# A one-core decoder step: the samples' outer products of keys and values in one pass over 96 stacked rows

## The chip, the cores and the metric

The kernel runs on one core of one Trainium2 chip. The metric is the device time of one launch in microseconds (us). Below, PE is TensorE, DVE is VectorE, ACT is ScalarE, POOL is GpSimd and SP is the engine whose queue loads the weights.

## The reference, cut to what matters

One decoder layer runs over 512 prompt tokens and 8 sample tokens (one new token for each of 8 sequences). Its linear attention (GLA) has 4 heads with keys of 128 and values of 256 numbers. Every sample carries a 128 x 256 state for each head, and gets one step of the recurrence:

```
S_t = diag(a_t) S_{t-1} + k_t^T v_t,   o_t = q_t S_t
GLA_HEADS = 4,  GLA_HK = 128,  GLA_HV = 256,  DEC_BATCH = 8
s_new = exp(b_last)[..., None] * s + einsum('bhsk,bhsv->bhkv', kc * exp(b_last - bc), vc)
```

For the samples this is, in each head, 8 outer products of a 128-vector with a 256-vector. All data is float32.

## The kernel before, in words

**Units.** The work of PE is a row of units. A unit is one 128-column slab of a weight matrix times the activations of all 520 tokens (512 prompt tokens, then 8 samples): 8 k-tiles x 3 products x 2 halves of 260 columns = 48 matmuls. The three products come from splitting float32 into a high part in fp32r and a low part, hi*hi + hi*lo + lo*hi. ACT makes the high part of the weights (`w_hi`), DVE the low part (`w_lo`). `step(n)` on ACT and on DVE waits until unit n is done and then makes the part for unit n+2. PE starts a unit only when its `w_lo` is there and its PSUM bank has been read.

**Queues.** Each engine works through its own instructions strictly in the order in which the code writes them, and semaphores order the engines among each other. No planner is involved. The stages that the change touches are `v` (8 units, in a loop of two turns over four units) and `gates` (24 units, 6 for each of the 4 heads, `s` = 0 to 5).

**Stage `v`.** After the third and the fourth unit of a turn (`c` = 2 and 3) PE runs `v_transposes` (calls e = 0 and e = 1): it turns two 128-row tiles of v into token-major form in PSUM (`pg`, banks 0 and 1), and the 8 sample columns into 8 rows of bank 2. ACT copies both out, into `vtok` and `vs`. The next call of `v_transposes` waits for the semaphore `s_v`, since it writes the same banks. DVE meanwhile makes `w_lo` and runs the taps of a depthwise convolution (`conv_taps`, line 2069), 6 or 8 instructions between two `w_lo`.

**Stage `gates`, head h.** After unit s=1, `k_transposes` puts the keys of the prompt into `pg` bank 2 and those of the samples into 8 rows of bank 3. ACT copies them to `KTK` and `ks8`. DVE spreads `ks8` over a block-diagonal `km` of 8 x (8 x 128) (line 2246). After unit s=2, `chunk_states` computes four products for the prompt into banks 2 and 3 (line 1059), followed by two `gram` products (line 1043). After units s=3 and s=4, `sample_outer` computes four of the eight outer products (line 1073) as plain float32 matmuls over 8 rows, between two `gram`s. After s=5 follow `sample_o_rows` (line 1083), in which eight matmuls with 32-column weights go to four groups of columns of the array, two more `gram`s and `prompt_o` (line 1103), which waits for DVE's last `merge` (line 2194).

**The tile x.** `vs` and `km` lie over 8 rows of the residual tile `x`. POOL spills those rows to DRAM before (`x_rows_d`, line 573) and brings them back afterwards (line 593), ahead of the `out` stage, which adds to `x` (line 1808).

Of the kernel before, what the change touches and what calls it, by code (L numbers as in the profile page):

```python
# [18 lines left out]
F32 = mybir.dt.float32  # L19
# [7 lines left out]
P = 128  # L27
D = 1024
# [36 lines left out]
NADA = 88  # L65
CG = 32
(SH1, SC1, GT1, SH2, SC2, GT2, SH3, SC3, GT3, SHF, SCF) = range(11)

# [77 lines left out]
def decoder_step(nc, a, o):  # L146
# [3 lines left out]
    with ExitStack() as ctx:  # L150
# [22 lines left out]
        h_lo = sb("h_lo", [P, KT, N], F32R)  # L173
        x = sb("x", [P, KT, N])
        BF = 2 * KT * N
# [60 lines left out]
        hs = sb("hs", [P, KT, NS])  # L236
        ks8 = sb("ks8", [NS, DK])
        tsum, troot, tw = (sb(f"token_{n}", [P, 5]) for n in ("sums", "root", "work"))
# [3 lines left out]

        x_rows = x[0:NS, 0:4, :].rearrange("p a n -> p (a n)")
        vs, km = x_rows[:, 0:D], x_rows[:, D:2 * D].rearrange("p (b n) -> p b n", b=NS)
        x_rows_d = nc.dram_tensor("x_rows_d", [NS, 4 * N], F32, kind="Internal").ap()
        ysrow, shf_rows, shf_s, shf_p = (d[0:p, 2 * j:2 * j + 2, :].rearrange("p a n -> p (a n)")[:, 0:D]
# [99 lines left out]

        s_vt, s_v = sem("v_transposed"), sem("vtok_ready")
        s_gt = sem("r_tanh_ready")
# [128 lines left out]
        def _(pool):  # L477
# [55 lines left out]
            for r in range(2):  # L533
                nc.gpsimd.affine_select(out=sel_o[:, r, :], in_=sel_o[:, r, :], compare_op=ALU.not_equal, fill=1.0,
                                        base=-4 * r, pattern=[[-CG - 1, 4]], channel_multiplier=1).then_inc(s_const, 1)
            assert n + 5 == CONSTS
            with pool.Fori(0, (LATE0 - ADA0) // 2) as i:
                for j in range(2):
                    ada_load(Lin(ADA0 + j, 2, i), w_ada, i * 512 + 256 * (ADA0 + j))
# [51 lines left out]
            pool.wait_ge(s_oe, 2 * HEADS)  # L591
            pool.wait_ge(s_xsp, 16)
            pool.dma_start(x_rows, x_rows_d).then_inc(s_xr, 16)
            for j in range(4):
# [5 lines left out]
            pool.wait_ge(s_os, HEADS)  # L600
            pool.dma_start(t_gg, back[2]).then_inc(s_gr["gg"], 16)
            pool.wait_ge(s_done, at["out"])
            late_load(4)
# [9 lines left out]
        def _(pe):  # L613
# [401 lines left out]
            def v_transposes(i, k, e):  # L1015

                for p in range(2):
                    pe.wait_ge(s_evac[p], Lin(at["v"] + 4 * k + 2 * e, 4, i).half().value(add=1))
                if i is not None or e:
                    pe.wait_ge(s_v, Lin(2 * k + e, 2, i).value())  # L1020
                for t in range(2):
                    for c in range(NC):
                        q = c * DV + t * P
                        nc.tensor.transpose(pg[:, q // 512, q % 512:q % 512 + P],
                                            sg[:, 2 * e + t, c * CH:(c + 1) * CH], ident[:])
                    last = nc.tensor.transpose(pg[0:NS, 2, t * P:(t + 1) * P], sg[:, 2 * e + t, NP:N], ident[:])
                last.then_inc(s_vt, 1)
# [19 lines left out]
            def k_transposes(h):  # L1047

                pe.wait_ge(s_gm, h.value(10, MIX["k"]))
                for c in range(NC):  # L1050
                    nc.tensor.transpose(pg[:, 2, c * CH:(c + 1) * CH], M_[:, 0, c * CH:(c + 1) * CH], ident[:])
                nc.tensor.transpose(pg[0:NS, 3, 0:DK], M_[:, 0, NP:N], ident[:]).then_inc(s_kt, 1)

            def chunk_states(h):

                pe.wait_ge(s_kr, h.value(2, 2))
                pe.wait_ge(s_gk, h.value(1, 1))
                for c in range(NC):
# [131 lines left out]
        def _(act):  # L1190
# [290 lines left out]
            with act.Fori(0, 2) as i:  # L1481
                for c in range(4):
# [7 lines left out]
                    if c >= 2:  # L1490
# [4 lines left out]
                                       pg[:, 0:2, :].rearrange("p a (c n) -> p (a c) n", c=2))  # L1495
                        nc.scalar.copy(vs[:, bass.ds(f, DV)], pg[0:NS, 2, 0:DV]).then_inc(s_v, 1)

# [27 lines left out]
            for hh in range(HEADS):  # L1525
                i, h = hh // 2, Lin(hh)
                for s in range(6):
# [8 lines left out]
                    if s == 1:  # L1536
                        act.wait_ge(s_kt, h.value(1, 1))
                        nc.scalar.copy(KTK, pg[:, 2, :].rearrange("p (c n) -> p c n", c=NC)).then_inc(s_kr, 1)
                        nc.scalar.copy(ks8[:], pg[0:NS, 3, 0:DK]).then_inc(s_kr, 1)
                        af(q8[:, 0:NS], tile(qk, h.value(2), NP, N), ACT.Copy).then_inc(s_q8, 1)  # L1540
                        exp(h, 2)
                        exp(h, 3)
# [98 lines left out]
        def _(dve):  # L1641
# [514 lines left out]
            with dve.Fori(0, 2) as i:  # L2156
                conv.loop(i, 28)
                for c in range(4):
                    step(Lin(at["v"] + c, 4, i))
                    for pair, at_0, per, j in ((1, 19, 6, 0), (2, 1, 8, 1)):  # L2160
                        conv_taps(pair, i * per + (at_0 + sum(t[j] for t in TAPS_V[:c])), TAPS_V[c][j])
            conv.end(2)
            conv_first(3)
# [50 lines left out]

            assert sum(TAPS_AT) == 14 + TAPS - 1
            for hh in range(HEADS):
                h = Lin(hh)
                for s in range(6):
# [19 lines left out]
                    if s == 1:  # L2238
# [6 lines left out]
                        dve.wait_ge(s_kr, h.value(2, 2))  # L2245
                        V.tensor_tensor(km, ks8[:].unsqueeze(1).to_broadcast([NS, NS, DK]),
                                        ident[0:NS, 0:NS].unsqueeze(2).to_broadcast([NS, NS, DK]),
                                        ALU.mult).then_inc(s_km, 1)
# [205 lines left out]
```

## Time and profile before

| what | value |
|---|---|
| time, median of 3 runs | 1457.17 us (1456.42 to 1457.93) |
| the profiled execution's own time | 1457.89 us |
| its span, first to last instruction | 1456.3 us |
| PE busy | 1406.0 us (97%) |
| DVE busy | 968.0 us (66%) |
| ACT busy | 539.2 us (37%) |
| POOL busy | 76.7 us (5%) |
| mean granted clock of PE | 0.987 |

Busy times are sums over instructions of one profiled execution. The span is shorter than the execution's own time by 1.6 us, which lie ahead of the first and behind the last instruction. The granted clock is the share of TensorE's full 2.4 GHz that the chip let it have. 0.5 is 1.2 GHz.

### The profile page before, as it was taken

How to read it: one execution, taken by the hardware profiler on the slowest of the kernel's cores; microseconds unless marked ns; L12 is line 12 of the kernel's file. 1: busy time of each engine (PE TensorE's matmuls, PEld its weight loads, DVE VectorE, ACT ScalarE, POOL GpSimd, SP SyncE). 2: the span in 40 equal slices, each digit the busy share in tenths (PEclk: the TensorE clock that was granted, in tenths of full speed). 3: DMA queues.
4: the chain of work that ended last, by engine and by line, in shares of the span. 5: the costliest groups of instructions: out<-in, count | busy, mean ns of one | idle time of the engine just before them, and what ended most of it. 6: DMA issues, size and time to landing. Idle time of an engine off the chain costs nothing.

```text
span 1456.3 us, 28769 instructions
## 1 busy us (share of the span) xinstructions
PE 1406.0 (97%) x11810; PEld 1361.6 (94%) x11810; DVE 968.0 (66%) x1675; ACT 539.2 (37%) x797; POOL 76.7 (5%) x114
## 2 busy tenths in 40 slices
PE   6999999999998999999999998999989999999996
PEld 5899999999997999999999997999989999999996
DVE  6446675357546588999888896765555676556745
ACT  5423343224436223534333237422352344324433
POOL 6100000010001000000000000000000000000000
PEclk9999999999999999999999999999999999999998
DMA  9754646454263223222424443525312333223221
GB/s 321 236 168 148 206 145 203 145 165 145 94 204 120 86 86 92 87 87 85 146 92 149 139 156 126 176 87 181 112 54 80 95 107 114 87 87 117 88 87 60
DMA packets 132541, 188.02 MB, mean 129 GB/s; under 512 B 4637, under 2 KB 112561, under 8 KB 132402
## 3 DMA queue, kind: packets, MB, share of 16 engines
q1 hardware_dynamic: 111388, 112.54, 24.4%
q0 software_dynamic: 16976, 65.40, 13.4%
q10 hardware_dynamic: 4070, 8.57, 1.6%
q8 instruction: 77, 1.26, 0.4%
q14 instruction: 30, 0.25, 0.1%
HBM read 173.00 MB, written 14.45 MB: 129 GB/s over the span
## 4 chain that ended last, share of the span: by engine, by line
PE 85%; DVE 8%; ACT 2%; DMA 2%; issue 1%; POOL 0%; DVEq 0%; ACTq 0%; POOLq 0%
PE pu L634 49%; PE pu L810 13%; PE pu L799 10%; PE pu L650 3%; PE pg L671 2%; PE pg L1043 2%; DMA work<-in_w_ada 1%; DVE w_lo L1653 1%; PE pg L1073 1%; ACT w_hi L1200 1%; PE pg L708 1%; PE pg L701 1%; PE pg L1103 1%; DVE work L2194 1%; DMA raw_a<-in_w_ada 1%
## 5 line engine op out<-in xcount | busy, mean ns | idle before, releaser
L1653 DVE TENSOR_TENSOR w_lo<-raw,w_hi 128x1024 fp32r<-128x1024 f32 x152 | 186.0, 1225 | 271.3 <-ACT w_hi L1200 271.0
L1200 ACT CAST w_hi<-raw 128x1024 fp32r<-128x1024 f32 x152 | 158.8, 1046 | 416.3 <-PE pu L634 373.8
L634 PE MATMUL pu<-h_hi,w_hi 128*128 128x260 f32 x1408 | 288.0, 286 | 1.9 <-DVE w_lo L1653 1.5
L634 PE MATMUL pu<-h_hi,w_lo 128*128 128x260 f32 x1408 | 284.1, 283 | 0.0
L634 PE MATMUL pu<-h_lo,w_hi 128*128 128x260 f32 x1408 | 283.6, 283 | 0.0
L634 PEld LDWEIGHTS pu<-h_hi,w_hi 128*128 128x128 f32 x1408 | 217.5, 189 | 4.0 <-DVE w_lo L1653 1.6
L634 PEld LDWEIGHTS pu<-h_hi,w_lo 128*128 128x128 f32 x1408 | 217.5, 189 | 0.0
L634 PEld LDWEIGHTS pu<-h_lo,w_hi 128*128 128x128 f32 x1408 | 217.3, 189 | 0.0
L2069 DVE SCALAR_TENSOR_TENSOR d<-u,cw,d 128x512 f32<-128x512 f32 x240 | 162.7, 744 | 0.0
L634 PE MATMUL pu<-f_hi,w_hi 128*128 128x260 f32 x704 | 143.1, 284 | 0.9 <-DVE f_lo L2010 0.9
L634 PE MATMUL pu<-f_hi,w_lo 128*128 128x260 f32 x704 | 141.8, 283 | 0.0
L634 PE MATMUL pu<-f_lo,w_hi 128*128 128x260 f32 x704 | 141.3, 282 | 0.0
L1319 ACT CAST w_hi<-raw 128x512 fp32r<-128x512 f32 x112 | 69.0, 620 | 123.8 <-PE pu L799 70.9
L634 PEld LDWEIGHTS pu<-f_hi,w_hi 128*128 128x128 f32 x704 | 108.3, 188 | 3.1 <-issue 1.9
L634 PEld LDWEIGHTS pu<-f_hi,w_lo 128*128 128x128 f32 x704 | 108.4, 188 | 0.0
L634 PEld LDWEIGHTS pu<-f_lo,w_hi 128*128 128x128 f32 x704 | 108.3, 188 | 0.0
L810 PE MATMUL pu<-h_hi,w_hi 128*128 128x260 f32 x512 | 103.5, 283 | 0.0
L810 PE MATMUL pu<-h_hi,w_lo 128*128 128x260 f32 x512 | 102.9, 282 | 0.0
L810 PE MATMUL pu<-h_lo,w_hi 128*128 128x260 f32 x512 | 102.8, 282 | 0.0
L1938 DVE TENSOR_TENSOR w_lo<-raw,w_hi 128x512 fp32r<-128x512 f32 x112 | 77.2, 692 | 19.6 <-ACT w_hi L1319 17.7
L810 PEld LDWEIGHTS pu<-h_lo,w_hi 128*128 128x128 f32 x512 | 78.8, 188 | 0.0
L810 PEld LDWEIGHTS pu<-h_hi,w_lo 128*128 128x128 f32 x512 | 78.7, 188 | 0.0
(344 smaller groups left out, 2394.2 us busy)
## 6 DMA issues: line engine op xcount, KB each, us to landing
raw_a<-in_w_ada POOLq DMA_DIRECT2D x30, 1024.0 KB, 7.9
raw<-in_w_in SPq DMA_DIRECT2D x28, 1024.0 KB, 5.2
raw<-in_ffn_up SPq DMA_DIRECT2D x22, 1024.0 KB, 5.3
raw<-in_ffn_gate SPq DMA_DIRECT2D x21, 1024.0 KB, 5.3
raw<-in_ffn_down SPq DMA_DIRECT2D x16, 1024.0 KB, 5.1
gates_d<-sg ACTq DMA_DIRECT2D x24, 260.0 KB, 2.1
raw<-in_ffn_down SPq DMA_DIRECT2D x8, 768.0 KB, 4.4
work<-gates_d POOLq DMA_DIRECT2D x2, 2080.0 KB, 8.8
```

The source lines that it names most:

```text
L634: last = mm(pu[p][:, e, 0:HALF], w[p][:, k, :], m[:, k, e * HALF:(e + 1) * HALF], start=(k == 0 and j == 0), stop=(k == k_tiles - 1 and j ...
L650: last = mm(pu[p][:, e, 0:HALF], w[p][:, k, :], m[:, k, e * HALF:(e + 1) * HALF], start=(k == 0 and j == 0), stop=(k == KT - 1 and j == 2))
L671: last = mm(pg[CG * g:CG * (g + 1), bank, c:c + 256], c_f[:, k, :], src[:, k, :], start=(k < 4), stop=(k >= 4), tile_position=(0, CG * g))
L701: last = mm(pg[:, slot, 10 * e:10 * e + 10], rows_a[:, slot, e * P:(e + 1) * P], sel[:], start=True, stop=True)
L799: last = mm(bank, w_block(w, j)[:, k, :], m[:, k, :], start=(k == 0 and n == 0), stop=(k == 3 and n == 2))
L810: last = mm(pu[p][:, e, 0:HALF], w_block(w, j + half)[:, k, :], m[:, 4 * half + k, e * HALF:(e + 1) * HALF], start=(half == 0 and k == 0 a ...
L1043: last = mm(pg[:, l % 2, c * CH:(c + 1) * CH], m, m if rhs is None else rhs[:, c * CH:(c + 1) * CH], start=True, stop=True)
L1200: nc.scalar.copy(w_hi[p][:], raw[:, slot, :, p * P:(p + 1) * P]).then_inc(s_hi, 1)
L1319: nc.scalar.copy(w_block(w_hi, j), src).then_inc(s_bhi, 1)
L1653: V.tensor_tensor(w_lo[p][:], raw[:, slot, :, p * P:(p + 1) * P], w_hi[p][:].bitcast(F32), ALU.subtract).then_inc(s_lo, 1)
L1938: V.tensor_tensor(w_block(w_lo, j), src, w_block(w_hi, j).bitcast(F32), ALU.subtract).then_inc(s_blo, 1)
L2069: conv.mark(V.scalar_tensor_tensor(d[:, t, 0:NP], flat(u[:, t:t + 1, bass.ds(tap + s, NP)]), cw[:, bass.ds((tap + s) * KT + t, 1)], d[:, t ...
```

## The change

The high and low parts of the samples' keys and values are stacked on three groups of 32 rows (rows 24 to 31 of each group are the samples), so that one fp32r matmul over 96 rows gives k_hi v_hi + k_hi v_lo + k_lo v_hi.

- PE: the transposes of the 8 sample columns become three ordinary float32 matmuls each, which take 32 columns as weights and the identity as moving data, and write to three groups of columns (`tile_position`). `sample_outer` keeps its calls, but its operands are fp32r on 96 rows.
- DVE: it subtracts to get the low part of v (32 x 256, in place behind the taps of units c = 2 and 3 of stage `v`) and of k (32 x 128, ahead of `km`, and `km` waits for it). `km` becomes 96 x 1024.
- Semaphores: `s_v`, for which `v_transposes` waits, is now set by DVE's subtraction instead of by ACT. `chunk_states` now waits for `s_km` too.
- POOL: four small instructions build the selector `sel_k` at the start. The spill and the restore of the rows of `x` grow from 8 to 96 rows, and the restore is issued behind the two reloads of gates instead of ahead of them.

```diff
+K3 = 3 * CG
-        x = sb("x", [P, KT, N])
+        kv, x = overlay(("kv", [P, 2, D], F32R), ("x", [P, KT, N], F32))
-        ks8 = sb("ks8", [NS, DK])
+        k3 = sb("k3", [K3, DK], F32R)
+        sel_k = sb("sel_k", [K3, NS])
-        x_rows = x[0:NS, 0:4, :].rearrange("p a n -> p (a n)")
-        vs, km = x_rows[:, 0:D], x_rows[:, D:2 * D].rearrange("p (b n) -> p b n", b=NS)
+        x_rows = x[0:K3, 0:4, :].rearrange("p a n -> p (a n)")
+        vs, km = kv[0:K3, 0, :], kv[0:K3, 1, :].rearrange("p (b n) -> p b n", b=NS)
...
+            nc.gpsimd.memset(sel_k[:], 0.0).then_inc(s_const, 1)
+            for j in range(3):
+                pool.wait_ge(s_const, CONSTS + 1 + j)
+                nc.gpsimd.affine_select(out=sel_k[:], in_=sel_k[:], compare_op=ALU.not_equal, fill=1.0,
+                                        base=-CG * j - (CG - NS), pattern=[[-1, NS]], channel_multiplier=1
+                                        ).then_inc(s_const, 1)
...
-            pool.wait_ge(s_xsp, 16)
-            pool.dma_start(x_rows, x_rows_d).then_inc(s_xr, 16)
...
             pool.dma_start(t_gg, back[2]).then_inc(s_gr["gg"], 16)
+            pool.wait_ge(s_xsp, 16)
+            pool.dma_start(x_rows, x_rows_d).then_inc(s_xr, 16)
...
-                    last = nc.tensor.transpose(pg[0:NS, 2, t * P:(t + 1) * P], sg[:, 2 * e + t, NP:N], ident[:])
+                    for g in range(3):
+                        last = mm(pg[CG * g:CG * (g + 1), 2, t * P:(t + 1) * P], sg[:, 2 * e + t, N - CG:N], ident[:],
+                                  start=True, stop=True, tile_position=(0, CG * g))
...
-                nc.tensor.transpose(pg[0:NS, 3, 0:DK], M_[:, 0, NP:N], ident[:]).then_inc(s_kt, 1)
+                for g in range(3):
+                    last = mm(pg[CG * g:CG * (g + 1), 3, 0:DK], M_[:, 0, N - CG:N], ident[:],
+                              start=True, stop=True, tile_position=(0, CG * g))
+                last.then_inc(s_kt, 1)
 
             def chunk_states(h):
 
                 pe.wait_ge(s_kr, h.value(2, 2))
+                pe.wait_ge(s_km, h.value(1, 1))
                 pe.wait_ge(s_gk, h.value(1, 1))
...
-                        nc.scalar.copy(vs[:, bass.ds(f, DV)], pg[0:NS, 2, 0:DV]).then_inc(s_v, 1)
+                        nc.scalar.copy(vs[:, bass.ds(f, DV)], pg[0:K3, 2, 0:DV]).then_inc(s_vh, 1)
...
-                        nc.scalar.copy(ks8[:], pg[0:NS, 3, 0:DK]).then_inc(s_kr, 1)
+                        nc.scalar.copy(k3[:], pg[0:K3, 3, 0:DK]).then_inc(s_kr, 1)
...
+                    if c >= 2:
+                        dve.wait_ge(s_vh, i * 2 + (c - 1))
+                        lo = vs[CG:2 * CG, bass.ds(i * 512 + 256 * (c - 2), DV)]
+                        V.tensor_tensor(lo, pg[CG:2 * CG, 2, 0:DV], lo.bitcast(F32), ALU.subtract).then_inc(s_v, 1)
...
+            dve.wait_ge(s_const, CONSTS + 4)
...
-                        V.tensor_tensor(km, ks8[:].unsqueeze(1).to_broadcast([NS, NS, DK]),
-                                        ident[0:NS, 0:NS].unsqueeze(2).to_broadcast([NS, NS, DK]),
+                        lo = k3[2 * CG:K3, :]
+                        chain.link(V.tensor_tensor(lo, pg[2 * CG:K3, 3, 0:DK], lo.bitcast(F32), ALU.subtract))
+                        V.tensor_tensor(km, k3[:].bitcast(F32).unsqueeze(1).to_broadcast([K3, NS, DK]),
+                                        sel_k[:].unsqueeze(2).to_broadcast([K3, NS, DK]),
                                         ALU.mult).then_inc(s_km, 1)
```

The first place is DVE's queue in stage `v`, at the end of the body of c = 2, behind its last tap (the names are those of the tiles, and the semaphores that an instruction waits for stand in brackets). Before:

```order
L2069 ISA [waits conv_step]
L2069 SCALAR_TENSOR_TENSOR d<-u,cw,d 128x512
L1652 REGISTER_ALU [waits raw0_loaded,unit_done]
L1653 TENSOR_TENSOR w_lo<-raw,w_hi 128x1024 [waits w_hi_ready]
L106 REGISTER_ALU
```

After the change, at the same place:

```order
L2083 ISA [waits conv_step]
L2083 SCALAR_TENSOR_TENSOR d<-u,cw,d 128x512
L2177 ISA
L2179 ISA [waits vtok_read_by_act]
L2179 TENSOR_TENSOR kv<-pg,kv 32x256
L1666 REGISTER_ALU [waits raw0_loaded,unit_done]
L1667 TENSOR_TENSOR w_lo<-raw,w_hi 128x1024 [waits w_hi_ready]
```

What moved: a subtraction that reads PSUM stands behind the taps and ahead of the next `w_lo`, and it is what now sets `vtok_ready` (`s_v`).

The second place is DVE's queue in a head of stage `gates`, unit s=1, where the masked keys are made. Before:

```order
L2174 TENSOR_TENSOR work<-lb 128x32x8 [waits gla_mix_ready]
L2175 TENSOR_TENSOR work<-lb 128x32x8
L2246 TENSOR_TENSOR x<-ks,ident 8x1024 [waits gla_k_read]
L2069 SCALAR_TENSOR_TENSOR d<-u,cw,d 128x512 [waits conv_step] x2
L1653 TENSOR_TENSOR w_lo<-raw,w_hi 128x1024 [waits w_hi_ready,raw0_loaded,unit_done]
```

After the change:

```order
L2192 TENSOR_TENSOR work<-lb 128x32x8 [waits gla_mix_ready]
L2193 TENSOR_TENSOR work<-lb 128x32x8
L2266 TENSOR_TENSOR k<-pg,k 32x128 [waits gla_k_read]
L2267 TENSOR_TENSOR kv<-k,sel_k 96x1024 [waits dve_step]
L2083 SCALAR_TENSOR_TENSOR d<-u,cw,d 128x512 [waits conv_step] x2
```

What moved: one instruction more stands ahead of the masked keys, and these wait for its end.

The third place is PE's queue in the same head, behind unit s=2, where `chunk_states` begins. Before:

```order
L634 MATMUL pu<-h_hi,w_lo 128x260 x2
L1059 MATMUL pg<-work 128x256 [waits gla_v_head_ready,gla_k_read]
L1059 MATMUL pg<-work 128x256 x3
L1043 MATMUL pg<-work 128x128 [waits gla_mix_ready]
L1043 MATMUL pg<-work 128x128 x3
```

After the change:

```order
L642 MATMUL pu<-h_hi,w_lo 128x260 x2
L1073 MATMUL pg<-work 128x256 [waits gla_v_head_ready,sample_k_masked,gla_k_read]
L1073 MATMUL pg<-work 128x256 x3
L1053 MATMUL pg<-work 128x128 [waits gla_mix_ready]
L1053 MATMUL pg<-work 128x128 x3
```

What moved: no instruction has another place, but the first product of `chunk_states` waits for `sample_k_masked` (`s_km`), for which before only the `gram` ahead of `sample_outer` waited, one unit later.

## Rows read from the trace of the kernel before

**Rows 1.** The page: busy time of each engine.

```profile
PE 1406.0 (97%) x11810; PEld 1361.6 (94%) x11810; DVE 968.0 (66%) x1675; ACT 539.2 (37%) x797; POOL 76.7 (5%) x114
```

**Rows 2.** The page: chain that ended last, shares by engine.

```profile
PE 85%; DVE 8%; ACT 2%; DMA 2%; issue 1%; POOL 0%; DVEq 0%; ACTq 0%; POOLq 0%
```

**Rows 3.** Timeline of PE, head 0: start, us, what; a float32 matmul counts x2.

```profile
690.33 1.99 PE L1073 MATMUL pg<-x 8*128 8x256 f32 x8
692.24 1.16 PE L1043 MATMUL pg<-work 128*128 128x128 f32 x8
...
693.48 0.40 PE L634 MATMUL pu<-h_lo,w_hi 128*128 128x260 f32 x2
693.72 0.40 PE L634 MATMUL pu<-h_hi,w_lo 128*128 128x260 f32 x2
```

**Rows 4.** Timeline of PE, stage v: calls e=0 and e=1 of v_transposes.

```profile
627.29 0.27 PE L1026 MATMUL pg<-ident,sg 128*8 128x128 f32 x1
627.40 0.60 PE L1024 MATMUL pg<-ident,sg 128*128 128x128 f32 x4
...
634.61 0.63 PE L1024 MATMUL pg<-ident,sg 128*128 128x128 f32 x4 [0.73 <-issue]
...
660.71 0.63 PE L1024 MATMUL pg<-ident,sg 128*128 128x128 f32 x4 [0.73 <-issue]
```

**Rows 5.** Timeline of PE, head 0: eight matmuls in four groups of columns.

```profile
708.92 1.07 PE L1083 MATMUL pg<-work,q 128*32 128x256 f32 x16
```

**Rows 6.** Timeline of DVE, stage v: taps behind units c=2, and w_lo.

```profile
631.00 5.45 DVE L2069 SCALAR_TENSOR_TENSOR d<-u,cw,d 128x512 f32<-128x512 f32 x8
636.37 1.22 DVE L1653 TENSOR_TENSOR w_lo<-raw,w_hi 128x1024 fp32r<-128x1024 f32 x1
...
655.56 5.38 DVE L2069 SCALAR_TENSOR_TENSOR d<-u,cw,d 128x512 f32<-128x512 f32 x8
```

**Rows 7.** Timeline of PE, heads 0 and 1: chunk_states, and unit s=5.

```profile
679.61 1.89 PE L1059 MATMUL pg<-work 128*128 128x256 f32 x8
...
703.02 0.48 PE L634 MATMUL pu<-h_hi,w_hi 128*128 128x260 f32 x2
...
734.92 1.89 PE L1059 MATMUL pg<-work 128*128 128x256 f32 x8
...
757.67 0.48 PE L634 MATMUL pu<-h_hi,w_hi 128*128 128x260 f32 x2
```

**Rows 8.** Timeline of DVE, heads 0 and 1: the masked keys.

```profile
681.65 1.21 DVE L2246 TENSOR_TENSOR x<-ks,ident 8x1024 f32<-8x1024 f32 x1
...
735.43 1.21 DVE L2246 TENSOR_TENSOR x<-ks,ident 8x1024 f32<-8x1024 f32 x1
```

**Rows 9.** Waits of PE, whole span: us in total, times, longest us.

```profile
PE pu L650 <- DVE h_lo L1800: 6.6, 2, 3.3
...
PE pg L1103 <- DVE work L2194: 3.4, 3, 1.1
```

**Rows 10.** Windows: busy (x) by engine, then PE clock, DMA share, GB/s.

```profile
455.00:460.00 5.00, 4.84 (x28) 4.87 (x29) 4.65 (x8) 4.54 (x7) 0.00 (x0) 0.66 0.53 219
...
824.00:828.00 4.00, 3.96 (x22) 3.96 (x23) 4.00 (x7) 0.00 (x0) 0.40 (x1) 0.62 1.06 391
...
1060.00:1064.00 4.00, 2.96 (x14) 2.99 (x15) 3.66 (x8) 3.66 (x7) 0.00 (x0) 0.57 0.00 0
```

**Rows 11.** Timeline of DVE, end of head 3: the last merges.

```profile
878.71 1.61 DVE L2194 COPY_PREDICATED work<-masks,pg 128x512 f32<-128x512 uint16 x2
```

**Rows 12.** Timeline of PE, end of head 3: prompt_o.

```profile
880.38 0.71 PE L1103 MATMUL pg<-work 128*128 128x128 f32 x4
```

**Rows 13.** Timeline of POOL: a load at the start, the last reload of gates.

```profile
42.34 1.78 POOL L483 DMA_DIRECT2D raw_a<-in_w_ada  x2 [4.42 <-PE pg L671]
...
933.45 0.88 POOL L601 DMA_DIRECT2D work<-gates_d  x1 [21.89 <-PE pg L1158]
```

**Rows 14.** Timeline of DVE: first addition to x in stage out.

```profile
1012.84 0.48 DVE L1808 SCALAR_TENSOR_TENSOR x<-pu,mod,x 128x260 f32<-128x260 f32 x1
```

More of the change, by code:

```diff
@@ L241, in decoder_step @@
         wa = sb("wa", [P, KT, CG])
-        x_rows = x[0:NS, 0:4, :].rearrange("p a n -> p (a n)")
-        vs, km = x_rows[:, 0:D], x_rows[:, D:2 * D].rearrange("p (b n) -> p b n", b=NS)
-        x_rows_d = nc.dram_tensor("x_rows_d", [NS, 4 * N], F32, kind="Internal").ap()
+        x_rows = x[0:K3, 0:4, :].rearrange("p a n -> p (a n)")
+        vs, km = kv[0:K3, 0, :], kv[0:K3, 1, :].rearrange("p (b n) -> p b n", b=NS)
+        x_rows_d = nc.dram_tensor("x_rows_d", [K3, 4 * N], F32, kind="Internal").ap()
         ysrow, shf_rows, shf_s, shf_p = (d[0:p, 2 * j:2 * j + 2, :].rearrange("p a n -> p (a n)")[:, 0:D]
@@ L345, in decoder_step @@
         s_l, s_b = sem("log1p_ready"), sem("b_ready")
-        s_vt, s_v = sem("v_transposed"), sem("vtok_ready")
+        s_vt, s_vh, s_v = sem("v_transposed"), sem("vtok_read_by_act"), sem("vtok_ready")
         s_gt = sem("r_tanh_ready")
```

## The prediction, made before the change was run

> **What bounds the kernel now.** I read the page first. PE is busy for 97% of the span and DVE for 66% [rows 1], and the chain of work that ended last lies on PE for 85% and on DVE for 8% [rows 2]. So what PE no longer does shortens the kernel nearly one for one, and so does a wait put into PE's queue lengthen it. The share of DVE is a mean: in stages `v` and `gates` it runs close behind PE, so I read the timelines of both engines side by side there. In the rows the reader is to compare the time at which DVE reaches an instruction with the time at which PE would now have to wait for it.
>
> **Outer products.** Four of them take from 690.33 to 692.24, 1.91 us, as plain float32 over 8 rows. An fp32r matmul of 260 columns in a unit takes 0.12 us: two of them start 0.24 us apart [rows 3]. An outer product has 256 columns, and becomes one such matmul. Four take 0.48 us, so each of the 8 calls saves 1.43 us, 11.4 us in all. That is the gain on offer. No row shows an fp32r matmul over 96 rows, but those of the units span 128 rows, and the plain ones over 8 rows are no faster for it. Bounds for one are 0.12 us, and 0.48 us if nothing is saved. I take 0.12.
>
> **Sample transposes.** One transpose of 8 columns costs 0.11 us (627.29 to 627.40) [rows 4]. Three ordinary float32 matmuls in three groups of columns take its place. The nearest row is the eight matmuls of 256 columns in four groups, 1.07 us [rows 5]. In proportion, three of 128 columns would take 0.2 us. One behind the other they would take 0.87 us, as a float32 matmul of 128 columns takes 0.29 us (1.16 us for four) [rows 3]. I take 0.35 us, nearer to the former because that row shows the groups running side by side, with something for start and end. Each call of `v_transposes` has two such places and grows by a = 0.5 us (0.2 to 1.5). There are four calls. In a head there is one place more, 0.24 us.
>
> The Trainium skill, TensorEngine Tiling (Array Packing), Key Properties, speaks against this edit: a change of tiling mode drains TensorE. Each place changes the mode twice. If a drain cost the 0.27 us that a short matmul shows from start to end [rows 4], a would be near 1.0 us and stage `v` would lose 5.3 us instead of the 4.0 us below.
>
> **The wait in stage `v`.** The transposes e=1 wait for `s_v`. ACT used to set it early. Now DVE sets it, behind the 8 taps of c=2. DVE ends those taps at 636.37 [rows 6], and nothing ahead of them changes: DVE is working off a backlog there. The subtraction reads 256 columns. By columns it is a quarter of a `w_lo` of 1.22 us [rows 6], 0.3 us, and with a fixed start 0.4 us. With 0.1 us for the semaphore PE can go on at 636.9. It was ready at 634.61 [rows 4], so it waits 2.3 us. The growth of e=0 lies inside this wait, that of e=1 does not: 2.3 + 0.5 = 2.8 us late.
>
> In the second turn DVE has caught up and starts from PE's own units, so both shift by 2.8. Before the shift the taps end at 655.56 + 5.3 = 660.9 [rows 6], with the subtraction and the semaphore 661.4. PE would begin e=1 at 660.71 [rows 4], plus 0.5 for the longer e=0. It waits 0.2 us. The second turn so adds 0.5 + 0.2 + 0.5 = 1.2 us. Stage `v`: 4.0 us longer (3.4 with a = 0.2, 6.8 with a = 1.5). Behind the waiting transposes stand the next units, and ACT's copies wait for the transposes.
>
> **The wait in the heads.** `chunk_states` waits for the masked keys, which DVE begins at 681.65 in head 0 and at 735.43 in head 1 [rows 8], for 1.21 us over the same 1024 columns. A subtraction of 128 columns and the wait for its end go ahead of it: by columns 0.15 us at least, I take 0.3 us (up to 0.5). With the 0.1 us of the semaphore PE can begin `chunk_states` at 683.26 instead of 679.61, and at 737.04 instead of 734.92 [rows 7]: waits of 3.65 and 2.12 us. The longer key transposes lie inside them. Heads 2 and 3 repeat heads 0 and 1 to within 0.05 us; in heads 0 and 2 DVE also multiplies gates in these units, which makes it later.
>
> From `chunk_states` to unit s=5 head 0 takes 23.41 us and head 1 22.75 us [rows 7]. The 0.66 us between them are places where PE waits for DVE's merges in head 0. After the new wait PE comes later to those and no longer waits. Each head saves 2 x 1.43 = 2.86 us of work. Head 0: 22.75 - 2.86 + 3.65 = 23.54 us, 0.1 us longer. Head 1: 22.75 - 2.86 + 2.12 = 22.01 us, 0.7 us shorter. Head 2 like head 0. In head 3 the end is set by DVE: its last merges end at 878.71 + 1.61 = 880.32 [rows 11], and `prompt_o` starts at 880.38 [rows 12]. DVE is not sooner there, so the gain of head 3 is 0. The heads: 0.1 - 0.7 + 0.1 + 0 = 0.5 us shorter. So of 11.4 us nearly all goes back into the wait.
>
> **The clock.** PE waited 3.3 us twice for `h_lo` [rows 9]. Both times the granted clock fell to its lower level (0.5, that is 1.2 GHz) right after: the windows that follow have means of 0.66 and 0.57 [rows 10]. It waited 1.1 us three times at `prompt_o` [rows 9], and one of them was followed by a fall (0.62) [rows 10]. A fall costs (1 - 0.66) x 5 = 1.7, (1 - 0.57) x 4 = 1.7 or (1 - 0.62) x 4 = 1.5 us of PE's work. The new waits of 3.65 us in heads 0 and 2 are longer than those that were followed by a fall both times, and DVE has the slack not to hide it. I count two falls at 1.65, 3.3 us. The shorter new waits (2.3, and 2.1 twice) may bring some more, and a fall of now may go.
>
> **What costs nothing.** POOL's four small instructions stand ahead of a load for which POOL already waits 4.4 us [rows 13]. The restore of 96 rows (0.8 MB instead of 0.07) is issued behind the reload at 933.45 [rows 13] and needed at 1012.84 [rows 14]. If that cover of some 70 us were gone, the transfer would cost a few us. The spill is as long ahead of stage `v`.
>
> **Sum.** 4.0 - 0.5 + 3.3 = 6.8 us longer. The profiled execution took 1457.89 us, 1.6 more than its span and 0.7 more than the median of 1457.17. I forecast 1464.0 against that median.
>
> **Rivals.**
> *The waits are there, but the clock holds.* Then 3.5 us remain: 1460.7. For it: two of three waits of 1.1 us passed without a fall. Against it: no wait of 3.3 us did.
> *More of both.* Falls after all five new waits (8.3 us) give 1469.0. With the column groups one behind the other (2.8 us) it is 1471.8.
> *The new waits are covered, and the kernel gets faster.* This needs DVE to reach the masked keys before PE has finished unit s=2. PE would then lose only the added matmuls, 4 x 0.5 + 4 x 0.24 = 3.0 us, and save 3 x 2.86 = 8.6 us: 5.6 us shorter, 1451.6. It decides once waits and falls together cost less than 5.6 us. I count 2.5 + 3.65 x 2 + 2.12 = 11.9 us of waits alone. Against it: in both heads DVE begins the masked keys only after PE has begun `chunk_states` [rows 7, 8]. For it: a gain of 1 us in DVE's queue would be worth one in each of three heads.
> *The one pass is no faster.* If a matmul over 96 rows took the 0.48 us of before, the three heads would keep 8.6 us more: 1472.6.
>
> **How the numbers follow.** Two falls, give or take one: 0.50. The clock holds: 0.17. More of both: 0.16. Covered: 0.12. One pass no faster: 0.05. The likeliest gives 1464.0. The range of 1459.5 to 1470.0 takes in the first two and most of the third, and leaves out some 0.2. The own range of the likeliest is 1461.5 to 1466.5. A change of under 0.2% (2.9 us) is about what a measurement of this kernel can't tell from none: the case in which the clock holds lies just above that bound, and I give it half of its chance. Faster 0.12, within 0.2% 0.10, slower 0.78.
>
> **What would show it.** The outer products at 0.48 us for four; PE waiting some 2.3 us for a DVE subtraction at the first e=1 and hardly at the second; PE waiting about 3.6, 2.1, 3.6 and 2.1 us for the masked keys; granted clocks under 1 behind two or more of these. Wrong would make it a DVE queue that is earlier or later against PE than now, or column groups that don't run side by side.

## The result and the profile after

The kernel became slower: 1465.26 us median of 5 runs (1461.67 to 1468.34), beside 1457.54 us (1456.42 to 1459.29) for the kernel before, 5 runs too. The ratio is 1.0049, with a 95% interval of 1.0037 to 1.0062: by it the kernel is 7.1 us longer, 5.4 to 9.0 (the two medians alone differ by 7.7). The forecast was 1464.0 us, slower. The profiled execution of the changed kernel took 1461.67 us, the shortest of the five, so its trace shows less of the loss than the median does. A second trace, of a long execution, is below (e6).

The page of the changed kernel, busy time, against [rows 1]:

```profile
PE 1397.4 (96%) x11838; PEld 1353.3 (93%) x11838; DVE 971.4 (67%) x1683; ACT 540.1 (37%) x797; POOL 77.4 (5%) x118
```

PE works 8.6 us less and the launch is 3.8 us longer (1461.67 against 1457.89): PE now stands for longer. Its waits over the whole span (us in total, times, longest), to be held against [rows 9]:

```profile
PE pg L1073 <- issue: 10.2, 4, 3.3
...
PE pg L1117 <- DVE work L2212: 4.6, 4, 1.2
...
PE pg L1032 <- DVE kv L2179: 2.4, 1, 2.4
```

Two of them are new: 10.2 us in four waits at the first product of `chunk_states` (L1073), and 2.4 us at `v_transposes` (L1032). "Issue" at L1073 hides a semaphore: DVE's timeline in head 0 shows what came just before.

```profile
688.48 0.29 DVE L2266 TENSOR_TENSOR k<-pg,k 32x128 fp32r<-32x128 f32 x1
688.80 1.22 DVE L2267 TENSOR_TENSOR kv<-k,sel_k 96x1024 fp32r<-96x1024 f32 x1
```

The masked keys end at 690.02, and PE goes on at 690.12. In PE's timeline (heads 0 to 3, with the idle time in brackets) `chunk_states` waits 3.25, 1.66, 3.25 and 2.02 us, and between two `gram`s stand the outer products as one pass:

```profile
690.12 1.97 PE L1073 MATMUL pg<-work 128*128 128x256 f32 x8 [3.25 <-issue]
...
699.48 1.05 PE L1053 MATMUL pg<-work 128*128 128x128 f32 x8
700.29 0.72 PE L1087 MATMUL pg<-kv 96*128 96x256 f32 x4
700.85 1.06 PE L1053 MATMUL pg<-work 128*128 128x128 f32 x8
701.66 0.48 PE L642 MATMUL pu<-h_hi,w_hi 128*128 128x260 f32 x2
...
743.85 1.97 PE L1073 MATMUL pg<-work 128*128 128x256 f32 x8 [1.66 <-issue]
...
799.23 1.96 PE L1073 MATMUL pg<-work 128*128 128x256 f32 x8 [3.25 <-issue]
...
853.27 1.97 PE L1073 MATMUL pg<-work 128*128 128x256 f32 x8 [2.02 <-issue]
```

Four outer products now take 0.56 us (700.29 to 700.85) where [rows 3] have 1.91. The `gram`s on both sides take less too. From the `gram` ahead to the unit behind, a call takes 2.18 us now, and took 3.82 in the kernel before:

```profile
753.85 1.05 PE L1043 MATMUL pg<-work 128*128 128x128 f32 x8
```

The unit behind it started at 757.67 [rows 7]; now the same goes from 699.48 to 701.66. So a call saves 1.64 us, of which 1.35 lie in the outer products themselves.

Stage `v`, PE's timeline, to be held against [rows 4]:

```profile
626.99 0.60 PE L1032 MATMUL pg<-ident,sg 128*128 128x128 f32 x4
627.51 0.42 PE L1035 MATMUL pg<-ident,sg 128*32 128x128 f32 x6
627.87 0.66 PE L1032 MATMUL pg<-ident,sg 128*128 128x128 f32 x4
628.45 0.42 PE L1035 MATMUL pg<-ident,sg 128*32 128x128 f32 x6
628.80 0.51 PE L642 MATMUL pu<-h_hi,w_hi 128*128 128x260 f32 x2
...
637.18 0.88 PE L1032 MATMUL pg<-ident,sg 128*128 128x128 f32 x4 [2.37 <-DVE kv L2179]
...
640.19 0.78 PE L642 MATMUL pu<-h_hi,w_hi 128*128 128x260 f32 x2
...
666.44 0.63 PE L1032 MATMUL pg<-ident,sg 128*128 128x128 f32 x4 [0.73 <-ACT sg L1501]
```

And DVE's timeline at the same places, against [rows 6]:

```profile
631.12 5.47 DVE L2083 SCALAR_TENSOR_TENSOR d<-u,cw,d 128x512 f32<-128x512 f32 x8
636.61 0.42 DVE L2179 TENSOR_TENSOR kv<-pg,kv 32x256 f32 x1
```

The subtraction stands behind eight taps and ends at 637.03, and PE follows at 637.18. From 637.18 to 640.19 the same call that took 1.81 us at 626.99 takes 3.01 us: the granted clock had fallen to 1.2 GHz. The windows of the changed kernel (busy by engine, then PE clock, DMA share, GB/s) show this fall, and none after the 3.25 us waits of heads 0 and 2:

```profile
636.00:641.00 5.00, 3.82 (x24) 2.42 (x25) 4.94 (x8) 0.97 (x2) 0.00 (x0) 0.66 0.25 76
689.00:697.00 8.00, 6.88 (x52) 6.70 (x53) 7.86 (x15) 1.54 (x3) 0.58 (x1) 1.00 0.27 97
796.00:800.00 4.00, 0.77 (x4) 0.72 (x5) 3.90 (x9) 2.69 (x4) 0.00 (x0) 1.00 0.79 279
```

From 800 us to the end of head 3 the granted clock stays at 1.00 as well.

For a balance that leaves the start of the launch out, I take the stretch from the first `v_transposes` to the `prompt_o` of head 3. Before it is 253.52 us (626.86 to 880.38, its end in [rows 12]), after 257.74 us (626.99 to 884.73): 4.2 us longer, with one fall of the clock in either, worth 1.7 us in both (granted clock 0.72 over 824 to 830 us before, and over 636 to 642 us now). Of the 4.2, stage `v` gives 4.8 (2.4 for the wait and 3 x 0.8 for the longer transposes, see below) and the heads give back 0.6.

```profile
884.73 0.71 PE L1117 MATMUL pg<-work 128*128 128x128 f32 x4 [1.22 <-DVE work L2212]
```

### The profile page after: what moved, and what is told of

Read it like the earlier page. It is cut to its first block, busy times and chain, and to the rows that moved or that the text cites. A ratio compares the mean times of both kernels' runs of the same rounds, so it can differ in the third digit from the quotient of the medians.

```text
span 1460.0 us, 28848 instructions
## 1 busy us (share of the span) xinstructions
PE 1397.4 (96%) x11838; PEld 1353.3 (93%) x11838; DVE 971.4 (67%) x1683; ACT 540.1 (37%) x797; POOL 77.4 (5%) x118
## 4 chain that ended last, share of the span: by engine, by line
PE 86%; DVE 7%; issue 2%; DMA 2%; ACT 2%; DVEq 0%; POOL 0%; ACTq 0%; POOLq 0%
PE pu L642 50%; PE pu L818 13%; PE pu L807 10%; PE pu L658 3%; PE pg L679 2%; PE pg L1053 2%; DMA work<-in_w_ada 1%; DVE w_lo L1667 1%; DVE d L2083 1%; PE pg L716 1%; PE pg L709 1%; DMA raw_a<-in_w_ada 1%; ACT w_hi L1214 1%; PE pg L1117 1%; PE pg L1073 1%
```

## The experiments

All ratios are to the kernel before on the same chip, with 95% intervals. "Falls" are stretches with a granted clock of 0.5 that the one trace of a kernel has between 600 and 890 us; the last column counts them. The kernel before has one there, the changed one has one.

| run | kernel | median us (lowest to highest, runs) | ratio | falls |
|---|---|---|---|---|
| e1 | k early | 1458.05 (1455.12 to 1462.38, 12) | 0.9999 [0.9988, 1.0010] | 2 |
| e2 | v early | 1460.00 (1458.29 to 1464.58, 12) | 1.0019 [1.0008, 1.0031] | 0 |
| e3 | both early | 1457.48 (1456.31 to 1461.52, 12) | 1.0000 [0.9989, 1.0011] | 0 |
| e4 | before, with the new wait | 1470.84 (1466.83 to 1473.61, 6) | 1.0078 [1.0060, 1.0097] | 3 |
| e5 | after, plain float32 outer products | 1471.86 (1470.86 to 1475.76, 5) | 1.0105 [1.0090, 1.0120] | 3 |
| e6 | after, unchanged, once more | 1464.47 (1459.98 to 1469.99, 6) | 1.0038 [1.0022, 1.0054] | 5 |
| e7 | both early, taps moved | 1457.95 (1454.98 to 1460.79, 12) | 1.0003 [0.9993, 1.0013] | 2 |
| e8 | after, restore first | 1463.55 (1460.61 to 1468.70, 6) | 1.0047 [1.0028, 1.0066] | 2 |
| e9 | both early, masked keys on POOL | 1461.70 (1458.38 to 1464.61, 12) | 1.0026 [1.0014, 1.0038] | 1 |
| e10 | both early, plain float32 outer products | 1460.43 (1458.28 to 1462.07, 12) | 1.0016 [1.0008, 1.0025] | 1 |
| e11 | both early, masked keys on ACT | 1454.15 (1450.96 to 1457.79, 8) | 0.9973 [0.9960, 0.9987] | 3 |
| e12 | e11, taps moved | 1459.52 (1455.42 to 1462.52, 12) | 1.0014 [1.0003, 1.0025] | 1 |

### e4: the wait alone, in the kernel before

```diff
                 pe.wait_ge(s_kr, h.value(2, 2))
+                pe.wait_ge(s_km, h.value(1, 1))
                 pe.wait_ge(s_gk, h.value(1, 1))
```

> The kernel before, with nothing added but chunk_states waiting for the masked keys. The theory of the waits: waits of 3.3, 1.8, 3.3 and 1.8 us, less 0.6 us twice at the merges, make it 9 us longer, and clock falls behind them up to 5 us more: 1466 to 1471 us. The rival that such a wait is taken back by slack behind it: within 3 us of the kernel before.

Measured: 13.2 us slower than before, inside the range expected. Its waits:

```profile
PE pg L1060 <- issue: 9.7, 4, 3.2
```

They are 9.7 us, and its trace has three falls (at 684, 776 and 801 us), which cost 6.8 us; two of them stand at the new waits. So one line of the change, a wait on a value that PE doesn't need at this place, costs more than the whole change does. The rest of the change earns part of it back.

### e5: what the single pass earns

```diff
-                    last = mm(pg[:, 2 + b // 2, (b % 2) * DV:(b % 2 + 1) * DV], km[:, 4 * r + b, :],
-                              vs[:, bass.ds(h.value(DV), DV)], start=True, stop=True)
+                    last = mm(pg[:, 2 + b // 2, (b % 2) * DV:(b % 2 + 1) * DV], km[:, 4 * r + b, :].bitcast(F32),
+                              vs[:, bass.ds(h.value(DV), DV)].bitcast(F32), start=True, stop=True)
```

> The changed kernel, with its outer products over 96 rows as plain float32 matmuls, all else as changed. The theory that the single pass is what pays back: four of them take 1.9 us again instead of 0.57, so PE has 1.35 us more at each of 8 places, 6 of them on the path (in head 3 DVE sets the end): 8 us slower than the changed kernel, near 1473 us. The rival that the saving was off the path anyway: within 2 us of the changed kernel.

Measured: 7.4 us slower than the changed kernel beside it (e6), by the medians; by the two ratios it is 9.8. PE's timeline in head 0:

```profile
700.12 1.89 PE L1087 MATMUL pg<-kv 96*128 96x256 f32 x8
701.85 1.06 PE L1053 MATMUL pg<-work 128*128 128x128 f32 x8
```

Four products take 1.73 us as float32 against 0.56 us. With the `gram`s beside them, from 699.24 to the next unit at 702.66, a call takes 3.42 us against 2.18 (699.48 to 701.66): the pass saves 1.24 us in each of 8 calls, 9.9 us. The wait for DVE at the end of head 3 shrinks from 1.22 to 0.28 us and takes 0.9 of that back. The stretch of e5 is 269.98 us with three falls (5.1 us), that of the changed kernel 257.74 us with one (1.7 us): net of them 8.9 us longer. The rival "one pass is no faster" falls. The other 0.4 us of the 1.64 saved in a call came with going from 8 rows to 96: plain float32 over 8 rows takes 3.82 us with its neighbours, over 96 rows 3.42.

### e1, e2, e3: the two waits taken away

e1 moves the subtraction of the keys ahead and lets `chunk_states` wait for it alone. It reads bank 3, which `chunk_states` writes; the masked keys read only SBUF.

```diff
-                pe.wait_ge(s_km, h.value(1, 1))
+                pe.wait_ge(s_km, h.value(2, 1))
...
             def outer_ready(h, r):
-                pe.wait_ge(s_km, h.value(1, 1))
+                pe.wait_ge(s_km, h.value(2, 2))
...
                         mix(h, 0)
+                        dve.wait_ge(s_kr, h.value(2, 2))
+                        lo = k3[2 * CG:K3, :]
+                        V.tensor_tensor(lo, pg[2 * CG:K3, 3, 0:DK], lo.bitcast(F32), ALU.subtract).then_inc(s_km, 1)
                         diff(h, 2)
```

> The changed kernel, with the subtraction of the keys' low part moved ahead on DVE (behind the first mix) and chunk_states waiting for it alone, not for the masked keys. The theory of the waits: the waits ahead of chunk_states (3.3, 1.7, 3.3 and 2.0 us in the changed kernel's trace) shrink to under 0.3 us, heads 0 and 2 wait some 0.6 us for merges again, and the kernel gets about 7 us shorter than the changed one in its profiled run (1461.7), plus the clock falls that those waits brought to other executions: 1454 to 1457 us. The rival that the wait is only a mark of DVE being full: the stall comes back at the next merges and the kernel stays within 2 us of the changed one.

e2 puts the subtraction of v between the taps of the first and of the second pair.

```diff
                         conv_taps(pair, i * per + (at_0 + sum(t[j] for t in TAPS_V[:c])), TAPS_V[c][j])
-                    if c >= 2:
+                        if c >= 2 and pair == 1:
                             dve.wait_ge(s_vh, i * 2 + (c - 1))
```

> The changed kernel, with the subtraction of the values' low part between the taps of the first pair and those of the second. The theory of the waits: the wait of 2.4 us ahead of the first e=1 goes, and with it the clock fall that followed it in the profiled run. Stage v gets 2.4 us shorter, or 4 us with the fall: 1459 to 1462 us in the median. The rival that the added column-group matmuls make stage v longer and not the wait: under 1 us of gain.

e3 has both edits.

> Both moves together. The theory of the waits: their gains add, and the kernel is faster than the one before the change by the three heads' saving less the added matmuls, about 5 us: 1451 to 1454 us, with a spread between executions as narrow as before (some 3 us), since few clock falls are left. The rival (DVE is the bound of both stages): at best level with the kernel before, 1457 us or more.

Measured: e1 is 6 to 7 us and e2 some 5 us shorter than the changed kernel. e2 is inside its range, e1 missed its range by 1 us. e3 is level with the kernel before, not faster than it as expected. Both new waits are gone from e3, but two others grew. Its waits of PE:

```profile
PE pg L1117 <- DVE work L2212: 4.9, 4, 1.5
PE pg L1053 <- DVE work L2212: 4.4, 9, 1.0
```

The kernel before waited 0.5 us at the `gram`s and 3.4 us at `prompt_o` [rows 9]. PE now arrives sooner at places where it needs DVE's `merge`, and DVE is no sooner. PE's timeline of e3, heads 0 and 1:

```profile
704.48 1.13 PE L1053 MATMUL pg<-work 128*128 128x128 f32 x8 [1.03 <-DVE work L2212]
...
739.71 1.89 PE L1073 MATMUL pg<-work 128*128 128x256 f32 x8
...
765.27 1.07 PE L1097 MATMUL pg<-work,q 128*32 128x256 f32 x16
```

The heads differ. Of the nine waits at the `gram`s four stand in head 0, four in head 2, one (0.31 us) in head 3 and none in head 1. From `chunk_states` to `sample_o_rows` head 1 took 28.69 us before (734.92 to 763.61) and takes 25.56 in e3: 3.1 us saved. Heads 0 and 2 save 1.0 us each, since DVE's merges take the rest. Head 3 saves 2.8 us there and loses 2.05 at its end, where `prompt_o` waits 1.49 us for DVE's last merge.

So the balance is 5.9 us saved in the heads, against 3.3 us more in stage `v` (628.35 to 678.13, before 626.86 to 673.34) and 1.9 us for the key transposes: 0.7 us shorter. The stretch of e3 is 251.15 us without a fall. The one of before is 253.52 us, 251.8 without its fall: 0.7 us shorter. Against e1, e3 should gain 1.6 us: the wait at the first e=1 is 2.36 us in e1 and 0.73 in e3. The two stretches, net of falls, differ by just that (252.8 against 251.15). The medians differ by 0.6 us, which is inside the intervals of the two (1.6 us each way).

### e10: the pass when DVE sets the pace

e3 with the edit of e5.

> Both subtractions moved ahead, the outer products over 96 rows as plain float32. In this version PE waits for DVE's merges, so 1.35 us more of PE work at each place should be taken back in part by those waits: slower than with the single pass by 4 to 6 us, 1462 to 1464 us, against 8 us if every outer product lay on the path.

Measured: 2.4 us slower than e3, each taken against its own runs of the kernel before, where 4 to 6 was expected: a miss. Net of its one fall the stretch of e10 is 254.7 us, 3.6 us longer than that of e3. The pass would save 9.9 us if every call lay on the path (e5), so more than half of it is lost in e3. Much of that shows as waits for merges: with plain float32 they were

```profile
PE pg L1117 <- DVE work L2212: 3.6, 4, 1.1
...
PE pg L1053 <- DVE work L2212: 1.3, 4, 0.4
```

4.9 us together, against 9.3 us in e3. The 4.4 us between the two is gain that was lost there.

### e6: the changed kernel once more

> The changed kernel once more, for a second trace and for the spread of its executions. The theory of the clock: the same waits of 3.3, 1.7, 3.3 and 2.0 us stand ahead of chunk_states and 2.4 us ahead of e=1, but another number of them is followed by a fall of the granted clock; each fall is worth 1.5 to 1.8 us, and the time follows 1460 us plus 1.7 us for each. Median 1463 to 1467 us. The rival that the executions differ by something else: another time with the same falls as in the first trace (one, behind the wait of 2.4 us).

The profiled execution of this run happened to be the longest of six, 1469.99 us, where the first was the shortest of five. It is 8.3 us longer by the same program. The waits at L1073 and L1032 read as in the first trace: 10.2 us in four, 2.4 us in one.

What differs is the clock. PE's timeline at head 0 and the windows of e6:

```profile
691.28 3.75 PE L1073 MATMUL pg<-work 128*128 128x256 f32 x8 [3.25 <-issue]
```

```profile
638.00:643.00 5.00, 4.61 (x31) 3.23 (x32) 4.97 (x8) 1.28 (x2) 0.00 (x0) 0.66 0.43 124
689.00:697.00 8.00, 5.72 (x20) 5.03 (x21) 7.09 (x13) 2.07 (x3) 0.00 (x0) 0.57 0.40 148
778.00:783.00 5.00, 4.96 (x29) 4.97 (x30) 5.00 (x8) 0.00 (x0) 0.39 (x1) 0.66 1.00 371
805.00:810.00 5.00, 5.00 (x26) 4.69 (x25) 4.86 (x10) 0.05 (x1) 0.11 (x1) 0.66 0.13 53
860.00:864.00 4.00, 3.66 (x10) 3.02 (x11) 2.83 (x5) 0.77 (x2) 0.00 (x0) 0.58 0.20 71
```

Five falls in stages `v` and `gates`, where the first trace had one. By these windows four cost 1.7 us each, and the one in head 0 twice that ((1 - 0.57) x 8 = 3.4): it begins inside the wait, at 690 us, and there eight records of the products take 3.75 us, against 1.97 us. Together they are 10.2 us against 1.7. The stretch is 265.27 us against 257.74, 7.5 us longer, as some of the lost clock falls into the wait itself. So between these two executions the difference is the clock's.

Of the five, four stand in or right behind one of the new waits. The one at 778 us stands behind an old one, of `prompt_o` in head 1. The fall of the kernel before stands behind the same wait in head 2, which ends at 824.04. PE's timeline of e6:

```profile
778.03 0.71 PE L1117 MATMUL pg<-work 128*128 128x128 f32 x4 [1.12 <-DVE work L2212]
```

The mean granted clocks of the other executions say the same. Of the eleven of the changed kernel, the three at 0.987 or more took 1459.98 to 1461.67 us, the six at 0.983 to 0.985 took 1463.21 to 1466.07 us, and those at 0.981 and 0.979 took 1468.34 and 1469.99 us. The kernel before, at 0.987, has a median of 1457.5 us (40 executions). At that clock the changed kernel is at 1460.29 and 1461.67 us, some 3 to 4 us longer; the rest of the 7.1 us goes with the clock.

### e8: the restore of x

```diff
             pool.wait_ge(s_oe, 2 * HEADS)
+            pool.wait_ge(s_xsp, 16)
+            pool.dma_start(x_rows, x_rows_d).then_inc(s_xr, 16)
...
             pool.dma_start(t_gg, back[2]).then_inc(s_gr["gg"], 16)
-            pool.wait_ge(s_xsp, 16)
-            pool.dma_start(x_rows, x_rows_d).then_inc(s_xr, 16)
```

> The changed kernel, with the restore of the 96 rows of x issued where it was before the change, ahead of the reloads of the gates. If the transfer is hidden in either place, no difference from the changed kernel (within 2 us of 1465). The rival that 0.8 MB more ahead of the reloads delays the gates: 2 us or more slower.

Measured: 1463.55 us beside 1464.47 us of e6, and the intervals overlap. The order of these transfers is worth nothing that shows.

### e7 and e12: taps moved, so that merges come sooner

```diff
-TAPS_AT = [1, 1, 2, 2, 0, 7] * 3 + [1, 1, 2, 1, 0, 0]
+TAPS_AT = [1, 0, 1, 2, 0, 9] * 2 + [1, 0, 1, 2, 0, 10] + [1, 0, 1, 2, 0, 0]
```

> Both subtractions moved ahead as before, and the convolution's taps moved from the middle of the heads (units s=1 and s=2) to their ends (s=5), since both moved left PE waiting 4.4 us in nine places for DVE's merges. If DVE's queue order there is what took the rest of the gain, those waits go and the kernel takes 1453 to 1455 us. If DVE's total work bounds the heads, the waits come back elsewhere (w_lo, last merges), and it stays at 1457 us.

> The same, with the taps also moved to the ends of the heads. With DVE shorter by 1.2 us in each head there is room for them there: no waits for merges are left ahead of the grams, 1453 to 1455 us. The rival that DVE's total over a head bounds it: the waits come back ahead of the key transposes and at the head of the tail, and the time is that of the version without moved taps.

Both missed. In e7 PE's wait for merges at the `gram`s fell from 4.4 to 1.6 us, but the taps now stand ahead of other work that PE needs, the key transposes (L1061) and the last unit's (L716):

```profile
PE pg L1061 <- DVE work L2253: 2.6, 2, 1.5
...
PE pg L1053 <- DVE work L2212: 1.6, 6, 0.4
...
PE pu L716 <- DVE lb L2312: 1.6, 1, 1.6
```

The three sum to 5.8 us where e3 waited 4.9 (4.4 at the `gram`s and 0.5 at the last unit). e12 shows the same three, 6.1 us against 3.3 in e11, and its stretch is 3.2 us longer net of falls. Its median is 5.4 us longer, and where the other 2 us come from stays open. This way of moving DVE's work about gains nothing.

### e9 and e11: the masked keys on another engine

e9 gives the multiply to POOL.

```diff
             for h in range(HEADS):
+                pool.wait_ge(s_km, 2 * h + 1)
+                nc.gpsimd.tensor_tensor(km, k3[:].bitcast(F32).unsqueeze(1).to_broadcast([K3, NS, DK]),
+                                        sel_k[:].unsqueeze(2).to_broadcast([K3, NS, DK]),
+                                        ALU.mult).then_inc(s_km, 1)
```

> Both subtractions moved ahead, and the masked keys (1.2 us of DVE in each head) made by POOL, which is idle there. The theory that DVE's work in the heads is what holds the version with both moves at the time of the kernel before: 1.2 us less of DVE in each head takes most of PE's 4.4 us of waits for merges away, 3 to 4 us faster, 1453.5 to 1455 us. The rival: POOL is so slow at it, or slows DVE down so much beside it, that outer_ready waits for it instead, and the time is 1457 us or more.

Measured: 3.5 us slower than before, and slower than e3. The timelines of POOL and of DVE at the same time:

```profile
682.86 2.12 POOL L588 TENSOR_TENSOR kv<-k,sel_k 96x1024 fp32r<-96x1024 f32 x1 [114.43 <-DVE k L2267]
```

```profile
683.15 2.12 DVE L2197 TENSOR_TENSOR work<-lb 128x256 f32<-128x256 f32 x1
```

A DVE instruction that takes 0.42 us without it (686.32 in the same trace) takes 2.12 us beside POOL's, in all four heads, and DVE has lost 1.7 us to save one instruction of 1.22 us. The Trainium skill (GPSIMD Engine Reference, Specifications) says that GpSimd shares its SBUF interfaces with VectorE and contends with VectorE instructions that have two SBUF inputs. The instruction held is of that kind, and by that rule the trace agrees. PE's waits for merges at the `gram`s are 6.8 us, against 4.4 in e3.

e11 gives it to ACT, as eight scaled copies at the start of unit s=2.

```diff
                     if s == 2:
+                        act.wait_ge(s_km, h.value(2, 1))
+                        for b in range(NS):
+                            last = af(km[:, b, :], k3[:].bitcast(F32), ACT.Identity, scale=sel_k[:, b:b + 1])
+                        last.then_inc(s_km, 1)
                         exp(h, 4)
```

> Both subtractions moved ahead, and the masked keys made by ACT, as eight scaled copies of 96 x 128 in a place in unit s=2 where ACT is idle. The theory that DVE's work in the heads takes the gain: DVE has 1.2 us less in each head and PE's 4.4 us of waits for merges fall to under 2 us, 2 to 4 us faster than with both moves alone: 1454 to 1456 us. The rival that DVE is no bound there, or that ACT makes w_hi late: 1457.5 us or more.

Measured: 1454.15 us, 0.9973 [0.9960, 0.9987] of the kernel before, 3.9 us shorter (2 to 6) and inside the range expected. This version beats both kernels. ACT's timeline and PE's waits at the `gram`s:

```profile
690.09 2.45 ACT L1561 ACTIVATE kv<-k,sel_k 96x128 fp32r<-96x128 f32 x8 [1.99 <-DVE sg L2249]
```

```profile
PE pg L1053 <- DVE work L2217: 3.3, 6, 1.1
```

ACT had been idle for 1.99 us ahead of the copies, and they end at 692.54, ahead of the `gram` and the outer products that need them (693.20 and 694.01). DVE has one instruction of 1.22 us less in each head, and the waits at the `gram`s are 1.1 us less than in e3. The `prompt_o` waits are as long as in e3. Its one trace is of its longest execution (1457.79 us, three falls). Its stretch is 251.98 us, 248.5 without the two falls inside it and the start of the third, 2.7 us less than that of e3; the medians differ by 3.3. So DVE's work in the heads did hold e3, as expected, though the waits at the `gram`s fell only to 3.3 us and not under 2.

## Why the prediction came out as it did

The sum forecast was 4.0 us in stage `v`, 0.5 us back in the heads and 3.3 us for the clock: 6.8 us. The total was right (7.1 us measured, 5.4 to 9.0). Three of its steps were not: the sample transposes cost more, the outer products save more, and the clock does not follow the waits as told. That the total still came out near is in part because the first two work against each other.

**Outer products: right in kind, too small.** The products save 1.35 us per call, not 1.43. But with the `gram`s beside them, which had no term in the sum, it is 1.64 us, 13 us in eight calls.

**Sample transposes: mis-sized.** A place takes the 0.35 us forecast (627.51 to 627.87), but what stands next to it became slower as well. PE's timeline of the kernel before, from the start of e=0 to the unit behind it:

```profile
626.86 0.60 PE L1024 MATMUL pg<-ident,sg 128*128 128x128 f32 x4
...
627.87 0.48 PE L634 MATMUL pu<-h_hi,w_hi 128*128 128x260 f32 x2
```

Four plain transposes took 0.43 us to the start of what follows (626.86 to 627.29 [rows 4]), and now take 0.52 and 0.58 (626.99 to 627.51, 627.87 to 628.45). The whole call grew from 1.01 to 1.81 us (626.99 to 628.80): a = 0.8, not 0.5. For the keys of a head it is 0.47 us, not 0.24, by the key transposes of before and of e3, from their start to the unit behind them:

```profile
673.34 0.60 PE L1051 MATMUL pg<-ident,work 128*128 128x128 f32 x4
...
673.81 0.48 PE L634 MATMUL pu<-h_hi,w_hi 128*128 128x260 f32 x2
```

```profile
678.13 0.65 PE L1061 MATMUL pg<-ident,work 128*128 128x128 f32 x4
...
679.07 0.51 PE L642 MATMUL pu<-h_hi,w_hi 128*128 128x260 f32 x2
```

So the term that failed is what a place costs its neighbours, which the sum put at nothing. The Trainium skill, TensorEngine Tiling (Array Packing), Key Properties, has a mode change drain TensorE. Slower neighbours are what that would look like, and the value lies between mine and the 1.0 us worked out from it, but no run here isolates the cause.

**The wait in stage `v`: right.** From e=0 to e=1 it is 10.19 us, before 7.75: 2.4 us late, forecast 2.3, for the reason forecast. The extra 0.2 us in the second turn is not there: PE waits 0.73 us for ACT as before [rows 4], since the subtraction ended 0.15 us ahead of it. Stage `v` costs 2.4 + 3 x 0.8 = 4.8 us, forecast 4.0; the term that failed is a.

**The waits in the heads: right, a little short.** From the key transposes to `chunk_states` head 0 took 6.27 us before (673.34 to 679.61) and takes 10.19 us now:

```profile
679.93 0.66 PE L1061 MATMUL pg<-ident,work 128*128 128x128 f32 x4
```

That is 3.9 us later, and in heads 1, 2 and 3 it is 2.3, 3.9 and 2.6 us, forecast 3.65, 2.12 and the same again. From `chunk_states` to `sample_o_rows` the heads save 3.9, 3.2, 4.0 and 3.3 us, forecast 3.5 and 2.9 in heads 0 and 1. Both were short by about as much, and the heads give back 0.6 us, forecast 0.5. Head 3 was put at no change; it is 0.4 us longer, as its last merges come later. e4 shows that the wait is the cause.

**The clock: right in mean, wrong as told.** "I count two falls", behind the waits of heads 0 and 2, since no wait of 3.3 us had passed without one. That step failed. In the first trace both 3.25 us waits pass at full clock, and the one fall is behind the 2.4 us wait that I had called one of the shorter. In e6 five falls come with the same waits, and e2, which keeps the four waits at `chunk_states`, has none in its trace. Over all fourteen traces, from 600 to 890 us, there are 25 falls. Every one begins within a wait of PE of 1.1 us or more, or within 1.5 us behind it. Of the waits of 3.2 us 6 of 12 had a fall, of those of 2.4 us 3 of 5, of those of 2.0 us 2 of 5, and of the 42 of 1.1 us at `prompt_o` 10. So in these traces a fall comes only with such a wait, and the length of the wait does not decide it. At equal clock the kernel is 3 to 4 us longer, and the first trace against that of before gives 4.2, so some 3 us of the 7.1 are the clock's. That is close to 3.3, but as a mean over executions with different numbers of falls. What picks the execution in which a fall comes was not found.

**The rivals.** "More of both" is what e6's trace shows in a single execution (1469.99 us, forecast 1469.0), and "the clock holds" is near the first (1461.67, forecast 1460.7). "Covered" was priced at 5.6 us faster. e3 built it, and it is worth 0.7 us in its trace and nothing in the median. I had counted 8.6 us of saving in full once the two waits were gone, and had put nothing on DVE's merges but the 0.66 us of head 0 and the end of head 3. In e3 the saving is 5.9 us: the merges leave heads 0 and 2 only 1.0 us each, and head 1 alone keeps all of its 3.1. The added transposes cost 5.2 us where 3.0 were counted.

**The restore and POOL's selector:** no cost, as forecast (e8).

## What to carry to other kernels

Ahead of a new wait, ask which byte the waiting engine needs: here PE needed the subtraction of 0.29 us that frees its bank, and not the 1.22 us behind it. Work taken off the bounding engine is earned only up to the next engine's work that it must meet; price a saving by that engine's next due time, and take work off that engine too. Two executions of one program can differ by more than the change, so count the falls of the clock in a trace before a cause is read from it. And weigh what stands beside a changed instruction too: here the neighbours moved by 0.15 to 0.3 us at each place.

## What was not expected of the hardware

- Waits of the same length (3.25 us) passed at a granted clock of 1.00 and were followed by 0.5. Each of the 25 falls in stages `v` and `gates` stands in or right behind a wait of PE, of 1.1 us or more. A fall costs 1.7 us; three, which began 1.0 to 1.3 us before the end of a wait of 3.2 us (e4, e6, e8), cost 3.4.
- A POOL multiply of 96x1024 (2.12 us) held a DVE instruction of 0.42 us for 2.12 us (e9).
- The `gram`s and transposes beside a place with column groups are slower: a place costs 0.40 to 0.47 us more, of which 0.15 to 0.23 us lie outside its own matmuls. The `gram`s beside plain float32 products over 8 rows are slower too, by 0.28 us per call against one pass over 96 rows.
- Eight scaled copies of 96x128 on ACT take 2.45 us, twice DVE's single multiply, and were still the cheaper choice (e11).
